# Expert weights of a mixture-of-experts layer in three 4 MB pieces per expert, in a ring of five

**Trace summary.** The page is one execution under the profiler, slowest core; times in us unless marked ns, Lnnn a source line. Parts: engine busy times, 40 slices in busy tenths (PEclk is TensorE's granted clock), DMA queues, the critical chain, the costliest instruction groups (busy, mean ns, idle before and its releaser), DMA issues.

```text
span 1162.6 us, 21034 instructions
## 1 busy us (share of the span) xinstructions
PE 978.7 (84%) x8255; PEld 495.0 (43%) x8256; DVE 464.6 (40%) x1008; ACT 280.0 (24%) x421; POOL 15.7 (1%) x42
## 2 busy tenths in 40 slices
PE   7999999987669988666969969697897899988975
PEld 6989999732114433212323423232342344423421
DVE  4987777733113323211313313131332333323324
ACT  5734364211112212111212212121211122211211
POOL 4000000000000000000000000000000000000000
PEclk9999999989889999888989999898999999988997
DMA  9864264979997999999999999999999999999996
GB/s 286 279 238 145 74 241 182 425 317 430 428 428 306 419 430 430 427 430 427 430 426 431 426 431 426 431 426 431 426 432 426 431 426 431 426 431 426 431 426 262
DMA packets 51417, 440.97 MB, mean 379 GB/s; under 512 B 8272, under 2 KB 11840, under 8 KB 26816
## 3 DMA queue, kind: packets, MB, share of 16 engines
q1 hardware_dynamic: 51248, 440.57, 91.2%
q10 hardware_dynamic: 144, 0.04, 0.0%
HBM read 438.95 MB, written 1.05 MB: 378 GB/s over the span
## 4 chain that ended last, share of the span: by engine, by line
DMA 46%; PE 42%; DVE 7%; issue 2%; SPq 2%; ACT 1%; DVEq 0%
DMA ring<-in_w_dn 34%; PE bank L935 16%; DMA ring<-in_w_gu 12%; PE bank L971 7%; PE bank L616 4%; PE bank L617 4%; PE bank L618 4%; PE bank L952 1%; DVE arena L1540 1%; DVE arena L1542 1%; DVE arena L1545 1%; SPq L422 1%; SPq L464 1%; PE bank L963 1%; PE bank L943 1%
## 5 line engine op out<-in xcount | busy, mean ns | idle before, releaser
L935 PE MATMUL bank<-ring,arena 128*32 128x512 f32 x3136 | 407.3, 652 | 114.8 <-DMA ring<-in_w_gu 113.8
L935 PEld LDWEIGHTS bank<-ring,arena 128*32 128x32 f32 x3136 | 114.4, 116 | 374.0 <-issue 199.3
L1539 DVE TENSOR_SCALAR arena<-bank 64x512 f32<-64x512 f32 x49 | 33.5, 683 | 430.7 <-PE bank L935 430.7
L971 PE MATMUL bank<-ring,arena 128*32 128x512 f32 x1568 | 182.7, 595 | 6.1 <-DMA ring<-in_w_dn 6.1
L1150 ACT ACTIVATE arena<-arena 64x512 f32<-64x512 f32 x49 | 30.9, 631 | 458.5 <-DVE arena L1539 458.5
L616 PE MATMUL bank<-split 128*128 128x256 f32 (+1 forms) x352 | 108.2, 307 | 1.8 <-DVE ring L1284 1.6
L617 PE MATMUL bank<-split 128*128 128x256 f32 (+1 forms) x352 | 106.4, 302 | 0.0
L618 PE MATMUL bank<-split 128*128 128x256 f32 (+1 forms) x352 | 106.3, 302 | 0.0
L971 PEld LDWEIGHTS bank<-ring,arena 128*32 128x32 f32 x1568 | 57.4, 109 | 89.3 <-issue 69.5
L1183 DVE TENSOR_TENSOR split<-ring,split 128x1024 fp32r<-128x1024 f32 x58 | 71.0, 1224 | 17.8 <-ACT split L1005 17.5
L1005 ACT CAST split<-ring 128x1024 fp32r<-128x1024 f32 x58 | 60.6, 1048 | 64.8 <-PE bank L618 63.5
(11 more groups left out here) (273 smaller groups left out, 842.1 us busy)
## 6 DMA issues: line engine op xcount, KB each, us to landing
ring<-in_w_gu SPq DMA_DIRECT2D x128, 2048.0 KB, 19.3
ring<-in_w_dn SPq DMA_DIRECT2D x64, 2048.0 KB, 22.1
ring<-in_w_in SPq DMA_DIRECT2D x10, 2048.0 KB, 10.0
ring<-in_w_in SPq DMA_DIRECT2D x2, 1024.0 KB, 8.8
ring<-in_w_bm SPq DMA_DIRECT2D x2, 1024.0 KB, 5.0
ring<-in_w_bf SPq DMA_DIRECT2D x2, 1024.0 KB, 7.3
ring<-in_w_o SPq DMA_DIRECT2D x1, 2048.0 KB, 8.2
h<-in_x SPq DMA_DIRECT2D x2, 512.0 KB, 4.0
```

The costliest lines, as they stand in the source:

```text
L935: last = pe.matmul(bank[0][SLOTS * q:SLOTS * (q + 1), :], xgT[:, part, k, :], slot(2 * third + k // HALF, k)[:, o:o + 512], start=(c == 0) ...
L971: last = pe.matmul(bank[2][r:r + SLOTS, :], actT[:, c, SLOTS * (k - GU_SLOTS):SLOTS * (k - GU_SLOTS + 1)], slot(2 * third + k // HALF, k)[ ...
```

**Old kernel.**

| what | value |
|---|---|
| median of 3 runs | 1165.62 us |
| the profiled execution's own time | 1164.65 us |
| its span in the trace | 1162.6 us |
| mean granted TensorE clock | 0.947 |
| PE, PEld, DVE, ACT busy | 84%, 43%, 40%, 24% |
| moved by DMA | 440.97 MB in 51417 packets, mean 379 GB/s |
| chain that ended last | DMA 46%, PE 42%, DVE 7%, issue 2% |
| in it, by line | loads of w_dn 34%, L935 16%, loads of w_gu 12%, L971 7% |
| loads of w_gu | 128 of 2048 KB, 19.3 us from issue to landing (median) |
| loads of w_dn | 64 of 2048 KB, 22.1 us from issue to landing (median) |

**Computes.**

```python
def moe_ffn(h, w_router, b_router, w_gu, b_gu, w_dn, b_dn):
    logits = xt @ w_router + b_router
    top_v, top_e = lax.top_k(logits, 4);  gate = softmax(top_v)
    ...                                   # tokens grouped by expert
    def expert_block(args):
        gu = xb @ w_gu[e] + b_gu[e]       # w_gu (32, 1024, 2048): 8 MB per expert
        x_glu, x_lin = split(gu, 2)
        act = clip(x_glu) * sigmoid(1.702 * clip(x_glu)) * (clip(x_lin) + 1)
        return act @ w_dn[e] + b_dn[e]    # w_dn (32, 1024, 1024): 4 MB per expert
    ...                                   # gated sum over each token's experts
for l in range(1):
    h = layer_norm(ALPHA * h + hybrid_mixer(h, ...))
    h = layer_norm(ALPHA * h + moe_ffn(h, ...))
```

**Change tried.** Each expert's weights come in three pieces of 4 MB: two of w_gu and one of w_dn, 32 KB per partition in one row. The host rearranges w_gu and w_dn so that each piece is one run in memory. The ring has five pieces (160 KB per partition; before 144 KB). The tables of the attention part (`vm`, `fv`, `sel` and others) move from the arena to the last tenth of the ring. Ten halves are asked for before the routing tables are known: expert 0, and 4 MB plus two halves of 2 MB of expert 1, the second of these halves ahead of all others. `released` counts three per item. The last expert's w_dn comes in four parts of 1 MB.

```diff
-SLOT_WORDS = GU_ROWS * 2 * D_FF
-SLOTS_E = 6
+PIECE_C = 4
+PIECE_WORDS = PIECE_C * 2 * D_FF
+PIECES_E, RING = 3, 5
+THIRD = 12288
+RING_WORDS = RING * PIECE_WORDS
+TAIL_PARTS = 4
...
-        ring = sb("ring", [P, 3 * THIRD])
+        ring = sb("ring", [P, RING_WORDS])
...
+        place[0], at[0] = ring[:, 3 * THIRD:RING_WORDS], 0
+        vm = take(TT * M_HEADS * (M_D + 1)).rearrange("p (a h d) -> p a h d", a=TT, h=M_HEADS)
+        fv = take(TT * 512).rearrange("p (a n) -> p a n", a=TT)
...
             sp.wait_ge(N_ps, M_HEADS)
             sp.wait_ge(V_ps, 4)
+            sp.wait_ge(num_sb, M_HEADS)
+            load_part(1, 1, MID, PIECE_WORDS, gu_early[1])
             sp.wait_ge(hm_ps, 2)
             sp.wait_ge(hf_lo_sb, 1)
-            for k in range(2):
-                load_slot(k, 0, 0)
+            load_part(0, 0, 0, PIECE_WORDS, piece_in[0])
             load_when_split(W_O1)
...
             sp.wait_ge(mix_ps, 2 * TT)
-            for k in range(HALF):
-                sp.wait_ge(slot_in[k], 16)
-                load_slot(k, 1, 2)
+            sp.wait_ge(piece_in[0], 16)
+            load_part(1, 0, 0, PIECE_WORDS, piece_in[0])
+            sp.wait_ge(piece_in[1], 16)
+            load_part(1, 1, 0, MID, piece_in[1])
             sp.wait_ge(tables, 1)
...
-            load_half(1, 16, HALF, 0, 0)
+            def wait_free(e, j):
+                e_held, j_held = (e - 2, j + 1) if j < DN else (e - 1, 0)
+                last = sp.value_load(last_item[0:1, at_e], min_val=0, max_val=MAX_ITEMS - 1)
+                sp.wait_ge(piece_in[j], e * 16)
+                sp.wait_ge(released, last * PIECES_E + (j_held + 1))
...
+            for q in range(TAIL_PARTS):
+                w = PIECE_WORDS // TAIL_PARTS
+                load_part(E - 1, DN, q * w, (q + 1) * w, piece_in[DN] if q == 0 else tail_in[q - 1])
...
                         if part == 0:
-                            pe.wait_ge(slot_in[k], e * 16 + 16)
+                            pe.wait_ge(piece_in[k], e * 16 + 16)
...
-                        if part == GU_ROWS - 1:
+                        if part == PIECE_C - 1:
                             last.then_inc(released, 1)
...
-                    for k in range(GU_SLOTS, SLOTS_E):
-                        pe.wait_ge(slot_in[k], e * 16 + 16)
+                    pe.wait_ge(piece_in[GU_PIECES], e * 16 + 16)
...
+        if name == "w_gu":
+            a = a[0].reshape(E, GU_PIECES, PIECE_C, P, 2 * D_FF).transpose(0, 1, 3, 2, 4)
+        elif name == "w_dn":
+            a = a[0].reshape(E, KC, P, D).transpose(0, 2, 1, 3)
```

More of the change, by code:

```diff
@@ L61 @@
 RWORDS = KC * 512
-ARENA = 9372
-GU_ROWS, DN_ROWS = 2, 4
-SLOT_WORDS = GU_ROWS * 2 * D_FF
-SLOTS_E = 6
-HALF = SLOTS_E // 2
-THIRD = HALF * SLOT_WORDS
-GU_SLOTS = KC // GU_ROWS
+PIECE_C = 4
+PIECE_WORDS = PIECE_C * 2 * D_FF
+PIECES_E, RING = 3, 5
+GU_PIECES = KC // PIECE_C
+THIRD = 12288
+RING_WORDS = RING * PIECE_WORDS
+ARENA = 5474
+TAIL_PARTS = 4
 SPLITS = 4
@@ L141, in build @@
         with ExitStack() as early:
-            early.enter_context(nc.sbuf_tensor("below_arena", [P, 3 * THIRD], F32))
+            early.enter_context(nc.sbuf_tensor("below_arena", [P, RING_WORDS], F32))
             arena_split = early.enter_context(nc.sbuf_tensor("arena_split", [P, ARENA], F32R))
-        ring = sb("ring", [P, 3 * THIRD])
+        ring = sb("ring", [P, RING_WORDS])
         first = ring[:, 0:THIRD]
@@ L187, in split_pieces, with piece @@
             return [w]
[L189 to L195, removed]
+        def piece(n):
+            o = n % RING * PIECE_WORDS
+            return ring[:, o:o + PIECE_WORDS]
+        free_piece = piece(PIECES_E * (E - 2) + 1)
+        norm_g, norm_b = free_piece[:, 0:D], free_piece[:, D:2 * D]
         h = sb("h", [P, TT, D])
@@ L238, in build @@
         hfT = fqT
-        assert at[0] == 2 * SLOT_WORDS
+        assert at[0] == PIECE_WORDS
         qk = take(2048).rearrange("p (b t) -> p b t", t=T)
@@ L242, in build @@
         assert at[0] == THIRD
-        place[0], at[0] = arena, 0
-        ln_g, ln_b = wo_mid[:, 0:D], wo_mid[:, D:2 * D]
-        moe_at = at[0]
-        gm = take(2048).rearrange("p (b t) -> p b t", t=T)
-        gf = take(2048).rearrange("p (b t) -> p b t", t=T)
-        mo = take(1024).rearrange("p (b t) -> p b t", t=T)
-        hmT = mo
-        hT = gf
-        moe_end, route_at = at[0], at[0]
+        place[0], at[0] = ring[:, 3 * THIRD:RING_WORDS], 0
         vm = take(TT * M_HEADS * (M_D + 1)).rearrange("p (a h d) -> p a h d", a=TT, h=M_HEADS)
@@ L260, in build @@
         row_mid = take(T).bitcast(BF16)
-        route_end = at[0]
         rowpack = take(T)
         upad = take(2 * (T + 4)).rearrange("p (b t) -> p b t", b=2)
+        colT = take(TT * 64).rearrange("p (a r) -> p a r", a=TT)
+        em = take(8).rearrange("p (a h) -> p a h", a=TT)
+        assert at[0] <= RING_WORDS - 3 * THIRD, at[0]
+        place[0], at[0] = arena, 0
+        ln_g, ln_b = wo_mid[:, 0:D], wo_mid[:, D:2 * D]
+        gm = take(2048).rearrange("p (b t) -> p b t", t=T)
+        gf = take(2048).rearrange("p (b t) -> p b t", t=T)
+        mo = take(1024).rearrange("p (b t) -> p b t", t=T)
+        hmT = mo
+        hT = gf
+        br = take(E)
+        table = take(2 * E + 2)[0:1, :].bitcast(I32)
+        items_end = table[:, 0:E + 1]
+        last_item = table[:, E + 1:2 * E + 1]
         small = take(256)
@@ L274, in build @@
         lrstd = small[:, 188:190]
-        colT = take(TT * 64).rearrange("p (a r) -> p a r", a=TT)
-        em = take(8).rearrange("p (a h) -> p a h", a=TT)
         assert at[0] <= ARENA, at[0]
[L280 to L300, removed]
+        at[0] = 0
         lg = take(TT * E).rearrange("p (a e) -> p a e", a=TT)
-        br = take(E)
         top8 = take(TT * 8).rearrange("p (a k) -> p a k", a=TT)
@@ L326, in build @@
         slot1 = take(TT * E).rearrange("p (a e) -> p a e", a=TT)
+        pick = take(TT * SLOTS).rearrange("p (a s) -> p a s", a=TT)
+        gated = take(TT * P).rearrange("p (a s) -> p a s", a=TT)
+        nbB = take(P // 2).bitcast(BF16)[0:32, :]
+        slot_gate = take(1)
+        selb = take(SLOTS // 2).bitcast(BF16)[0:96, :]
+        at[0] += at[0] % 2
+        ownerT = arena_split[:, at[0]:at[0] + TT * P].rearrange("p (a t) -> p a t", a=TT)
+        take(TT * P)
+        assert at[0] <= 2048, at[0]
+        at[0] = 2048
+        xg = take(XCOLS)
+        xgT = take(KC * SLOTS).rearrange("p (c b s) -> p c b s", b=TILES, s=SLOTS)
+        actT = take(KC * SLOTS).rearrange("p (c s) -> p c s", s=2 * SLOTS)
+        glu, sig = (take(512) for _ in range(2))
+        act_pad = wo_mid[:, 0:512]
+        zeros = glu
+        glu, sig, act = (a[0:2 * SLOTS, :] for a in (glu, sig, act_pad))
+        lin = half_act = act
+        assert at[0] <= 4096, at[0]
+        at[0] = 4096
+        ydn_hi = arena_split[:, at[0]:at[0] + 512]
+        take(512)
         ydn_lo = arena_split[:, at[0]:at[0] + 512]
         take(512)
-        assert at[0] <= route_end, (at[0], route_end)
         mask3 = sb("mask3", [P, TT, 3, E], BF16)
         nbb = sb("nbb", [96, 1], BF16)
[L332 to L336, removed]
         x_in = sem("x_in"); wg_in = sem("wg_in"); par_in = sem("par_in"); gb_in = sem("gb_in")
@@ L344, in build @@
         hi_sb = sem("hi_sb"); lo_sb = sem("lo_sb"); unit_used = sem("unit_used")
-        slot_in = [sem(f"slot_in{k}") for k in range(SLOTS_E)]
+        piece_in = [sem(f"piece_in{k}") for k in range(PIECES_E)]
+        gu_early = [sem(f"gu_early{e}") for e in range(2)]; dn_early = sem("dn_early")
+        tail_in = [sem(f"tail_in{q}") for q in range(1, TAIL_PARTS)]
         out_done = sem("out_done")
@@ L435, in _ @@
             sp.dma_start(wr[:, :, :], chunks(w_router[0])).then_inc(wr_in, 16)
+            sp.dma_start(br, b_router[0:1, :].to_broadcast([P, E])).then_inc(br_in, 16)
             def load_when_split(n):
@@ L451, in _, with source, load_part @@
                                          bias_part[g][32 * q:32 * q + 32, :]).then_inc(bias3_in, 16)
+            def source(e, j):
+                w = w_gu if j < GU_PIECES else w_dn
+                if isinstance(e, int):
+                    return (w[e, j] if j < GU_PIECES else w[e]).rearrange("p c n -> p (c n)")
+                part = w[bass.ds(e, 1), j] if j < GU_PIECES else w[bass.ds(e, 1)]
+                return part.rearrange("a p c n -> p (a c n)")
+            def load_part(e, j, a, b, done):
+                sp.dma_start(piece(PIECES_E * e + j)[:, a:b], source(e, j)[:, a:b]).then_inc(done, 16)
+            DN, MID = GU_PIECES, PIECE_WORDS // 2
             sp.wait_ge(N_ps, M_HEADS)
             sp.wait_ge(V_ps, 4)
[L455 to L464, removed]
+            sp.wait_ge(num_sb, M_HEADS)
+            load_part(1, 1, MID, PIECE_WORDS, gu_early[1])
             sp.wait_ge(hm_ps, 2)
             sp.wait_ge(hf_lo_sb, 1)
-            for k in range(2):
-                load_slot(k, 0, 0)
```

(98 more changed lines are left out.)

**After the run.**

| | before | after |
|---|---|---|
| median | 1165.05 us (6 runs, 1163.84 to 1166.31) | 1156.13 us (6 runs, 1154.57 to 1159.44) |
| the profiled execution's own time | 1164.65 us | 1154.61 us |
| its span | 1162.6 us | 1152.4 us |

A forecast was written before the change was run, and what follows sets the result against it. The prediction took the transfers to bound the kernel from about 242 to 1148 us. From 1165.6 us it took 2.4 (start) and 5 (rate), added 2 (end), giving about 1160 us, between 1151 and 1168.

The forecast's parts named there:

- What bounds the kernel: From about 242 to 1148 us the transfers bound it: DMA share 1.01 at 428 GB/s, one stalled slice at 306 GB/s.
- The rate: Expert stream: 32 KB rows give at most 1.5% more, some 13 us of 900; taken as half a per cent, 5 us.
- The start: Before the stream: 2 MB more fetched early gains 4.9 us, first release 2.5 us later; net 2.4 us gained.
- The stall in the middle: At an expert with several items: the same gain is eaten by w_dn's later start, which waits for all 4 MB; nothing.
- The end: After the last w_gu landing: 32 records left, not 16; w_dn matmuls start 2 us later, four parts bring nothing; 2 us lost.
- strongest way to the other side: Whole kernel: rate stays 428 GB/s, middle stall 3 us longer, end 2 us lost: 1168.5 us; slower by over 0.2%: 0.18.

**Why the prediction was right in its direction and too small in its size.**

The change made the kernel 8.9 us faster (1165.05 to 1156.13 us, ratio 0.9925), where the forecast was 5.6 us faster. The main cause is the length of the row: **a piece's 32 KB per partition travel as one packet and not as two, and the stream, which bounds the kernel for some 900 us, moves 432 GB/s and not 428.** With rows of 16 KB put back into the changed kernel, and nothing else, it took 1163.34 us, so the row is worth 7.2 us (7.9 by the ratios to the kernel before; good to about 2 us). The rest of the gain is 2 MB more that are fetched before the first item, less what coarser pieces cost. The gains of rate, start and stall were each put too low and the loss at the end about right, so no term's error made up for another's; the step that missed most is the size of the rate term.

- **What bounds the kernel.** The prediction had the transfers bound it from about 242 us on. That held: the chain of waits after runs through landings of w_gu to 1126.42 us, and the whole gain is in when these landed, 12.0 us earlier, less 1.8 us behind them.
- **The rate.** This term was mis-sized: it was put at half a per cent, 5 us, and measured 432 over 428, 0.9%, or 7.2 us by the run. The mechanism, a fixed cost per packet, was right. Its rival, a cost per transfer, was ruled out: with 16 KB rows the kernel took 1163.34 us in 4 MB transfers and 1163.42 us in 2 MB ones. The forecast drew a line through 93 ns for a packet of 2 KB (from 352 GB/s) and the time of one of 16 KB, which gave 18 ns per packet and 1.5%. Its fixed part was too large: the rates with rows of 8, 16 and 32 KB (422, 428 and 432 GB/s) give 9 to 11 ns. The packet records of the kernel before show why: the 2 KB packets in 120 to 150 us take 93.5 ns on average but 84 at the median, so the figure held some slow ones; a line through 84 ns and the 613 ns of a 16 KB packet (the median) leaves some 8 ns. The forecast called 1.5% an upper bound, which it was, but the cut from there to half a per cent had no number behind it and was too deep. One reason for it, that the row might be split again into packets of 16 KB, didn't come true: the page counts 38460 packets, and 50236 with 16 KB rows put back.
- **The start.** Predicted: 4.9 us gained by 2 MB fetched where the queues are nearly idle, 2.5 us lost since the first release comes after 4 MB are used, net 2.4. Measured: with those 2 MB fetched only after the first release, and all else as changed, the kernel took 1161.50 us, so fetching them early gains 5.4 us. The later release costs 1.1 us by the bytes that this kernel and the one before had moved by 262 us, and 1.3 us by the issue of the first load that waited for a release. Before and after (start, us, queue, what):

```profile
239.76 0.33 SPq L464 DMA_DIRECT2D ring<-in_w_gu  x1
```

```profile
241.03 0.33 SPq L465 DMA_DIRECT2D ring<-in_w_dn  x1
```

The net is about 4 us. Counted from the start of the first item, the load was issued after 3.7 us before the change and after 5.8 us with it, 2.1 us more, near the 2.5 foreseen; but in the changed kernel the item also began 0.8 us earlier (235.26 and not 236.07 us). With rows of 8 KB put into the changed kernel it began at 236.21, so nothing shows that the 0.8 us come from the change.
- **The stall in the middle.** The stream stops once where an expert with several items holds the ring. The forecast called the effect there nothing; the stall became 1.5 us shorter (the queues idle for 5.6 us and not 7.1 in 359 to 368 us). With rows of 16 KB put back it was 6.2 us, 0.9 shorter than before. These are single traces, and no run shows which part of the change shortened it.
- **The end.** Predicted 2 us lost, because the last w_gu piece leaves twice the matmuls behind its landing. From that landing to the end it takes 26.0 us where it took 24.2. The size was in part luck. The line that it was read from, 8 records in 1.94 us at a granted clock of 0.50, would make 3.9 us of 16 records more. But the 8 records after those took 1.29 us, and after the change 24 records took 4.48 us, at a clock between 0.50 and 0.92. The two lines before that followed the first 8 records:

```profile
1140.36 0.43 PE bank L943 x4
1140.79 1.29 PE bank L935 x8
```

The kernel with 16 KB rows has the same pieces, and its chain (start, us, what) shows the same end, 25.8 us from the landing at 1133.66 to the end of the span at 1159.5 us:

```profile
1103.29 30.37 DMA ring<-in_w_gu
...
1133.70 4.37 PE bank L962 x24
...
1143.54 3.50 PE bank L1001 x30
```

So 24 + 4 + 8 records follow the landing in either, and before it was 8 + 4 + 8. No run was made with w_dn's last load in one part; that its four parts bring nothing fits the chain, in which the w_dn matmuls wait for no landing.

Set against each other, a gain of 7.2 us for the row and 5.4 us for the 2 MB fetched early leave 3.7 us of losses in 8.9 measured, if the parts add. Release and end are 3.1 us of these (1.3 and 1.8), where 4.5 were foreseen. With the shorter stall as a further gain some 2 us of losses stay unplaced, which is no more than the uncertainty of each measured difference. The forecast's strongest way to the other side was a rate that stays at 428 GB/s and a stall 3 us longer, put at 1168.5 us (its own terms, 1165.6 - 2.4 + 3 + 2, give 1168.2). The kernel with 16 KB rows shows the first half of it, but at 1163.34 us: its stall was shorter and not longer, and the start gave about 4 us and not 2.4.

**What to carry to other kernels.**

Where a stream of large loads bounds a kernel for its whole length, a row that is twice as long still pays at 16 KB: 0.9% of the rate, and 1.4% from 8 to 16 KB. Whether the transfers are of 2 or of 4 MB made no difference here. Lay the weights out so that each partition's part of a piece is one run, and count the packets on the page to see that it stayed one. Room in a ring is worth what can be fetched ahead of the first release, its bytes over the rate; coarser pieces give part of that back at the first release and behind the last landing.

**What the runs showed of the hardware.**

The changed kernel was run with rows of 8, 16 and 32 KB, and streamed at 422, 428 and 432 GB/s. On each of the 16 engines a packet takes 16 times its bytes over the rate: 310.6 ns for 8 KB, 612.5 for 16 KB, 1213.6 for 32 KB. Within the rounding of the rates these lie on a line, with 601 to 604 ns for each 16 KB and 9 to 11 ns for each packet. With the rates counted to a tenth from the packet records (421.9, 428.5 and 431.7 GB/s) both steps of the row give 9 to 10 ns. Where on a packet's way these 9 to 10 ns are spent, no run shows. Without them the rate would be some 436 GB/s, an estimate from the same figures. The Trainium skill, "DMA: Bandwidth & Descriptors", section "Where 436 GB/s comes from", puts the ceiling of the 16 ports at 435.2 GB/s; the traces agree, as no kernel here streams faster than 432 GB/s over 600 us and the estimate of 436 meets that ceiling within its rounding. The same page, section "Why small descriptors are slow (HBM only)", names, as one of two mechanisms, a fixed overhead of about 3 cycles per packet on a bus inside the engines, which is 3.5 ns by estimate at the 850 MHz that the other section gives. The runs here show 9 to 10 ns for all that is fixed in a packet, and for what a packet costs the measurement decides.

The first item begins at half the clock. Windows of the kernel after, around the first release:

```profile
230.00:232.00 2.00, 0.77 (x4) 0.27 (x4) 1.63 (x8) 0.86 (x3) 0.00 (x0) 1.00 0.14 57
232.00:234.00 2.00, 0.94 (x8) 0.93 (x8) 1.00 (x4) 1.17 (x1) 0.00 (x0) 0.66 0.00 0
234.00:236.00 2.00, 0.92 (x6) 0.21 (x8) 1.25 (x5) 0.00 (x0) 0.00 (x0) 0.50 0.00 0
236.00:238.00 2.00, 2.00 (x16) 0.59 (x12) 0.55 (x3) 0.00 (x0) 0.00 (x0) 0.50 0.00 0
238.00:240.00 2.00, 2.00 (x20) 0.41 (x15) 0.00 (x0) 0.00 (x0) 0.00 (x0) 0.63 0.03 8
240.00:242.00 2.00, 2.00 (x24) 0.54 (x20) 0.00 (x0) 0.00 (x0) 0.00 (x0) 1.00 0.07 16
242.00:244.00 2.00, 2.00 (x24) 0.60 (x20) 0.00 (x0) 0.00 (x0) 0.00 (x0) 1.00 0.95 262
```

The columns are the stretch, its length, the busy time of PE, PEld, DVE, ACT and POOL, the granted clock, the DMA share and GB/s. TensorE was busy for 2.63 of the 6 us from 230 to 236. The granted clock fell in the stretch from 232 us on and was 0.50, the level of 1.2 GHz, from 234 to 238 us; after TensorE had been busy without a break from 236 us on it was 1.00 (2.4 GHz) again from 240 us. From 232 to 242 us the DMA share is 0.00 to 0.07: the stream waits for this item's first release, and so the matmuls at the lower level there delay it.
